# Differential attention heads: second score phase, its maximum and both exponentials in the step's second slot

**Profile.** The page is one execution under the profiler, slowest core; times in us unless marked ns, Lnnn a source line. Parts: engine busy times, 40 slices in busy tenths (PEclk is TensorE's granted clock), DMA queues, the critical chain, the costliest instruction groups (busy, mean ns, idle before and its releaser), DMA issues.

```text
span 2686.4 us, 33983 instructions
## 1 busy us (share of the span) xinstructions
PE 2572.6 (96%) x12825; PEld 2109.3 (79%) x12825; DVE 1148.6 (43%) x2307; ACT 899.2 (33%) x1572; POOL 227.4 (8%) x105
## 2 busy tenths in 40 slices
PE   7999999899999999999999999988999999999997
PEld 6787777677888888888878777776778888888886
DVE  5565566655322223223336546666532232232333
ACT  5554444443202212112236444445332021120222
POOL 1110111122000000000211101111210000000011
PEclk9999999999999999999999999999999999999998
DMA  5200000211111111111221000002111111111112
GB/s 169 63 25 24 24 25 24 71 48 40 47 55 47 47 47 47 55 44 58 94 79 32 25 17 24 24 24 87 40 42 52 47 47 52 42 55 47 47 47 78
DMA packets 219021, 131.71 MB, mean 49 GB/s; under 512 B 15222, under 2 KB 213920, under 8 KB 218664
## 3 DMA queue, kind: packets, MB, share of 16 engines
q1 hardware_dynamic: 213208, 114.64, 14.7%
q10 hardware_dynamic: 5712, 15.73, 1.5%
HBM read 117.73 MB, written 12.62 MB: 49 GB/s over the span
## 4 chain that ended last, share of the span: by engine, by line
PE 82%; DVE 7%; issue 5%; ACT 4%; DVEq 1%; DMA 0%; SPq 0%; ACTq 0%; POOL 0%; POOLq 0%
PE ps L1142 72%; PE ps L1294 2%; PE ps L1274 2%; PE ps L1221 2%; DVE probs L921 1%; PE ps L1296 1%; ACT probs L643 1%; ACT pt_hi L661 1%; DVEq L928 1%; DVE probs L949 1%; DVE pt_lo L972 1%; PE ps L1123 1%; DVE part L835 0%; DVE v_parts L842 0%; ACT wide_hi L656 0%
## 5 line engine op out<-in xcount | busy, mean ns | idle before, releaser
L1142 PE MATMUL ps<-wide_hi,w_hi 128*128 128x512 f32 x3008 | 961.0, 401 | 40.6 <-DVE v_parts L842 17.0
L1142 PE MATMUL ps<-wide_lo,w_hi 128*128 128x512 f32 x3008 | 937.6, 393 | 0.0
L1142 PE MATMUL ps<-wide_hi,w_lo 128*128 128x512 f32 x3008 | 935.8, 392 | 0.0
L1142 PEld LDWEIGHTS ps<-wide_hi,w_hi 128*128 128x128 f32 x3008 | 552.4, 190 | 172.3 <-issue 63.3
L1142 PEld LDWEIGHTS ps<-wide_lo,w_hi 128*128 128x128 f32 x3008 | 570.9, 190 | 122.8
L1142 PEld LDWEIGHTS ps<-wide_hi,w_lo 128*128 128x128 f32 x3008 | 570.0, 189 | 122.5
L723 ACT ACTIVATE w_hi<-w_raw 128x1024 fp32r<-128x1024 f32 x112 | 117.8, 1052 | 453.0 <-PE ps L1142 443.6
L643 ACT ACTIVATE probs<-probs,neg_max,slope 128x256 f32<-128x256 f32 (+7 forms) x256 | 202.5, 792 | 169.2 <-DVE neg_max L936 112.5
L727 ACT ACTIVATE ring<-ring 128x1024 f32<-128x1024 f32 x64 | 67.8, 1059 | 487.8 <-DVE ring L1077 487.8
L972 DVE TENSOR_TENSOR pt_lo<-ps,pt_hi 128x512 fp32r<-128x512 f32 (+3 forms) x216 | 126.4, 585 | 236.2 <-ACT pt_hi L661 235.7
L1097 DVE TENSOR_TENSOR xt<-ps,xt 128x1024 f32 x48 | 58.8, 1225 | 387.2 <-PE ps L1142 387.2
(11 more groups left out here) (139 smaller groups left out, 1838.3 us busy)
## 6 DMA issues: line engine op xcount, KB each, us to landing
w_raw<-in_w_up_dram SPq DMA_DIRECT2D x128, 256.0 KB, 3.0
w_raw<-in_w_down_dram SPq DMA_DIRECT2D x128, 256.0 KB, 3.0
w_raw<-in_w_in_dram SPq DMA_DIRECT2D x92, 256.0 KB, 3.3
w_raw<-in_w_out_dram SPq DMA_DIRECT2D x36, 256.0 KB, 3.0
x_saved<-xt ACTq DMA_DIRECT2D x16, 512.0 KB, 2.6
xt<-x_saved SPq DMA_DIRECT2D x16, 512.0 KB, 5.4
o_out<-cum_saved ACTq DMA_DIRECT2D x2, 2048.0 KB, 7.9
out_dram<-rows SPq DMA_DIRECT2D x4, 1024.0 KB, 6.5
```

What stands on the lines that cost most here:

```text
L1142: mm = T.matmul(ps[p][:, bass.ts(t, BANK)], w, h[:, bass.ts(t, BANK)], start=(start and n == 0), stop=(stop and n == 2))
```

**Timings so far.**

| what | before |
|---|---|
| median of 3 runs | 2688.2 us (2686.99 to 2688.43) |
| the profiled execution | 2688.19 us |
| span in the trace | 2686.4 us |
| PE busy | 2572.6 us (96%) |
| DVE busy | 1148.6 us (43%) |
| ACT busy | 899.2 us (33%) |
| chain that ended last | PE 82%, DVE 7%, issue 5%, ACT 4% |
| PE idle until `combine` (DVE line 949) | 22.1 us in 24 waits |
| granted PE clock, mean | 0.984 |

**Reference program.**

```python
def diff_attention(q, k, v, lam, lam_init, g_sub, slopes):
    B, S, H, _, d = q.shape                     # S = 1024, H = 4, two maps, d = 64
    for i in range(S // Q_BLOCK):               # Q_BLOCK = 128: eight steps of a head
        q0 = i * Q_BLOCK
        kend = q0 + Q_BLOCK
        s = jnp.einsum('bqhmd,bkhmd->bhmqk', q[:, q0:kend], k[:, :kend]).astype(jnp.float32) * scale
        ...
        s = jnp.where(allowed, s - slopes[:, None, None, None] * dist, NEG)
        p = jax.nn.softmax(s, axis=-1)
        a = p[:, :, 0] - lam * p[:, :, 1]
        outs.append(jnp.einsum('bhqk,bkhe->bqhe', a.astype(v.dtype), v[:, :kend]))
```

**Patch.** One block of the slot list is changed. It acts on differential steps with more than four key blocks and two slots: query blocks 5, 6 and 7 of each of four heads in each of two layers, 24 steps. Before, phase 1 of the scores (and its maximum) stands in the first slot, the exponential of map 0 in the first slot and that of map 1 in the second. After, phase 1, its maximum and both exponentials stand in the second slot. `combine` keeps its place in the first slot of the next step. No arithmetic is added or taken away.

```diff
         wide = phases(t) == 2
         for j in range(2):
-            at = (j + 2 if len(now) >= 4 else j) if wide else 0
+            at = (j + 2 if len(now) >= 4 else 1 if t >= FIRST_A * NQ else j) if wide else 0
             now[min(at, len(now) - 1)].exps.append(j)
-        now[1 if wide and len(now) >= 4 else 0].second = wide
+        now[1 if wide and len(now) >= 2 and t >= FIRST_A * NQ else 1 if wide and len(now) >= 4 else 0].second = wide
```

**Estimate beforehand.** The prediction took PE to bound the kernel where the change acts, though not without gaps. Net of what is given back, eight heads at 3.5 us made 28 us, hence 2716 us, 8 times in 10 between 2700 and 2736.

**After the run.** Slower: a run takes 1.1% more time than it did.

| what | before | after |
|---|---|---|
| median | 2687.6 us (2684.2 to 2688.4, 4 runs) | 2715.6 us (2714.7 to 2717.7, 4 runs) |
| ratio | 1 | 1.0107, 95% interval 1.0094 to 1.0119 |
| span in the trace | 2686.4 us | 2714.4 us |
| PE busy | 2572.6 us (96%) | 2584.5 us (95%) |
| PE idle until the combine | 22.1 us, 24 times | 53.7 us, 30 times |

The change makes the kernel 28 us slower. From the first to the last combine of the differential heads the first layer takes 266.6 us (320.4 to 587.0 us) instead of 254.8 (318.6 to 573.4), the second 266.2 instead of 254.3: 23.7 of the 28.0 us by which the span grew lie between those combines. Of the other 4.3 us, 1.8 lie ahead of the first of them (318.6 against 320.4 us), where nothing is changed, and 2.5 between the two stretches.

A forecast was written before the change was run, and what follows sets the result against it.

The forecast's parts named there:

- lost filling: Block 6 of head 4, before PE's transposes: without the second scores ahead of them, 0.74 us idle becomes about 1.5 us.
- loop: Second scores to next transposes: 6.9 us against 4.5 to 6 us of PE work; three slots each wait one to two us more.
- The wait of the next first scores for the maximum: On PE, the next step's first scores wait about 0.2 us for the maximum.
- What is given back: Second scores no longer wait for the first maximum; earlier V split on VectorE takes up part of waits like block 7's 1.76 us.
- Head 4: The head followed through step by step: about 3 us net more.
- The others: The differential heads other than head 4: between 2.5 and 6 us more each.
- eight heads at 3.5 us: All differential heads over both layers: 3.5 us more each, 28 us together.

**Why the prediction came out right, and which of its terms did not.**

The forecast was 2716 us within 2700 to 2736; it took 2715.6 us. The direction, the place and the total were right. The terms inside the total were not all right, and errors cancelled; that the total came within 0.4 us is luck.

The main cause of the 28 us: the second phase of scores left the place where it filled PE's wait for the combine. The combine joins the two softmax maps on VectorE, and PE's transposes need it. It stands behind the step's first maximum, so it ends at its own time, and PE, with 0.6 to 0.95 us less work ahead of the transposes, waits the longer. With only these scores put behind the first slot's transposes, and all else as before, the wait for the combine rose from 22.1 to 45.0 us and the kernel took 2729.4 us. The whole change has 53.7 us of this wait, so the lost filling is 22.9 of the 31.6 us added. Late exponentials have no part in these 22.9: VectorE waited 2.6 us for exponentials in that kernel, 2.3 us before the change and 7.5 us after it. 5.9 of the 22.9 us are a wait that only changed place (before the change PE waited them in front of the second scores), which leaves 17.0 us net. The other 8.7 of the 31.6 us came with the still later scores, maximum and exponentials; what the earlier V split and low parts gave back (13.5 us) is more than that. All waits together grew by 17.2 us, and the rest of the 28 us is mostly the clock.

Step by step:

- The lost filling was forecast as 0.74 us becoming about 1.5 us in block 6 of head 4. It became 1.60 us, and 1.42 us with only the second scores put behind the transposes. Right.
- The loop (second scores, maximum, exponentials, combine, next transposes) was forecast to make block 6, block 7 and the next step's first slot wait one to two us more each. This term was too large. With the exponentials cut to 128 columns (the rest of the softmax left out) the waits in blocks 6 and 7 of head 4 hardly moved (1.60 to 1.46 us, 2.21 to 2.21 us), and only 5.4 us of the whole kernel's waiting went. The loop binds in block 0 of the next head (0.75 us where there was none) and in head 7, where one wait of 3.7 us stands against 2.1 us with only the second scores put behind the transposes. The lengths were nearly right: from block 6's second scores to block 7's transposes 6.8 us passed (6.9 forecast), with 4.1 us of work on PE (4.5 to 6 forecast). But the combine stands behind two things, the exponentials and the next step's first maximum, and here they ended 0.3 us apart, the exponentials at 360.56 us, the maximum at 360.86 (rows below the list). With the exponentials shortened the maximum still held the combine. So the forecast counted one stretch twice, once as lost filling and once as loop.
- The wait of the next first scores for the maximum was forecast as 0.2 us in each step. In the kernel after, these scores do not show up in the view of PE's waits at all, and the 5.9 us that the second scores had waited for the first maximum were gone. The weight loads ahead of the first scores waited for the second maximum 6 times, 1.0 us in total: 0.2 us each, but in 6 of 24 steps.
- What is given back was named: the split of V (7.0 us less waiting) and the second scores' wait (5.9 us). The 6.5 us less before values were not in the forecast sum. Head 4 was forecast at 3 us; from its first combine to the next head's it grew by 2.2 us (62.5 to 64.7 us). The others were forecast between 2.5 and 6 us, and none of them lay there: head 5 took 1.0 us more, head 6 2.0 us more, and head 7 6.6 us more to its last combine. Over both layers that is 23.7 us where eight heads at 3.5 us were to make 28.
- The clock was missing. It costs 8.6 us of the 28 (51.6 against 43.0 us lost). The forecast of 28 us was for waits alone, which grew by 17.2 us. The loop sized too large and the clock left out made up for each other. (In three more executions the clock took 11 to 14 us more than the 43.0.)

The end of the second exponential and of the first maximum in the kernel after, ahead of block 7's first transposes of head 4, and VectorE's first operation for the combine:

```profile
360.37 0.19 ACT L643 ACTIVATION_READ_ACCUMULATOR probs<-probs,neg_max,slope 128x1 f32 x1
...
360.78 0.08 DVE L921 DVE_READ_ACCUMULATOR2_ANT row_max<- 128x1 f32 x1
360.78 0.16 DVE L944 RECIPROCAL inv_sum<-row_sum 128x1 f32<-128x1 f32 x1
```

The clock at work, in three equal stretches around block 7's first transposes of head 4 and behind them. First the kernel after (start and end, us, PE busy, PEld, DVE, ACT, POOL, then the granted clock, DMA share and GB/s):

```profile
360.00:364.00 4.00, 1.70 (x14) 1.37 (x12) 3.54 (x9) 2.44 (x7) 0.00 (x0) 1.00 0.00 0
364.00:368.00 4.00, 4.00 (x12) 3.09 (x12) 0.97 (x2) 0.86 (x1) 2.37 (x1) 0.57 0.02 4
368.00:372.00 4.00, 4.00 (x20) 2.77 (x19) 1.34 (x4) 0.00 (x0) 0.00 (x0) 1.00 0.49 131
```

PE was busy for 1.70 of 4 us; then the granted clock is 0.57, mostly at the lower level (1.2 GHz), and 12 records of matmuls fill the time of 20. Its timeline there:

```profile
362.65 0.63 PE L1274 MATMUL ps<-ident_r,probs 128*128 128x128 f32 x4 [2.21 <-DVE probs L949]
...
363.79 0.96 PE L1142 MATMUL ps<-wide_hi,w_hi 128*128 128x512 f32 x2
364.55 1.05 PE L1142 MATMUL ps<-wide_lo,w_hi 128*128 128x512 f32 x2
...
368.19 0.62 PE L1142 MATMUL ps<-wide_hi,w_hi 128*128 128x512 f32 x2
```

Two matmuls take 1.05 us after the gap and 0.62 us once the clock is back. The same stretches with the whole change, but the second scores at the start of the second slot:

```profile
360.00:364.00 4.00, 2.55 (x17) 1.99 (x18) 3.62 (x7) 2.07 (x3) 0.26 (x1) 1.00 0.01 4
364.00:368.00 4.00, 4.00 (x20) 3.27 (x19) 2.07 (x5) 0.00 (x0) 2.14 (x1) 1.00 0.15 28
```

Here the gap before the transposes was nearly as long (2.13 us), but PE was busy for 2.55 us around it and the clock held. So the price of a wait is not its length alone. Nor does such a fall come with the change only. The kernel before, with gaps of 0.78 and 1.76 us there, had the same:

```profile
360.00:364.00 4.00, 2.25 (x6) 1.87 (x7) 2.44 (x6) 2.49 (x4) 1.12 (x1) 0.76 0.01 4
364.00:368.00 4.00, 4.00 (x15) 3.17 (x15) 0.00 (x0) 0.00 (x0) 1.24 (x1) 0.81 0.41 105
```

Its two stretches lost 1.7 us (4 us times 0.24 and 0.19), the kernel after 1.7 us as well (4 us times 0.43). This place shows how the clock costs time; it is no part of the 8.6 us.

The Trainium skill, "TensorE: Matmul & The Clock Gate", Part 1 (the HAM clock gate), says that the gate sets the array's clock by how busy the engine has lately been, and passes half of the pulses when it has not. The traces agree with that in kind: the clock fell around and behind PE's gaps, and to half. With the second scores right behind the first slot's transposes it was 0.50 in the stretch from 364 to 368 us, after PE had been busy for 1.87 of the 4 us before.

What stays open: the split between lost filling and loop holds for waiting, and to a few us. The loop's part is 8.7 us by the difference to the kernel with only the second scores put behind the transposes, and 5.4 us by the run with short exponentials. How the clock's 8.6 us fall on the one and the other was not separated.

**What to carry to other kernels.**

Before moving work of the bounding engine to another place, ask what wait it stands in front of: here work ahead of a wait that ends at its own time was free, and the same work behind it was paid for (24 moves of 0.6 to 0.95 us made 17.0 us of waiting net). When operations form one chain across engines (here scores, maximum, exponentials), move them together: the scores without the exponentials were 24 us worse than with both, and in that kernel's timeline the waiting exponential holds up what stands behind it on ScalarE, and by that the next maximum and the combine. And a total that comes true does not show that its terms did; add up the waits and the clock of the traces before believing it.

**What the hardware showed that was not expected.**

The granted clock was a term of its own, between -3 and +25 us among these kernels of nearly the same work. With PE's waits up by only 18.7 us, the scores behind the transposes brought the clock down to 0.975 and lost 25.2 us by it, more than by the waits. And it differed between executions of one kernel on one chip: with narrow exponentials one execution took 2695.9 us at 0.985 and three took 2705.4 to 2706.8 us at 0.981. The span times one minus the clock gives 40.4 and 51.4 us, a difference of 11 us, about the 10 us that they are apart.
